# Matmuls whose results nobody reads, added to routing and to the start of the expert stages

**Trace summary.** The page is one execution under the profiler, slowest core; times in us unless marked ns, Lnnn a source line. Parts: engine busy times, 40 slices in busy tenths (PEclk is TensorE's granted clock), DMA queues, the critical chain, the costliest instruction groups (busy, mean ns, idle before and its releaser), DMA issues. The chain is left out here.

```text
span 1720.9 us, 35447 instructions
## 1 busy us (share of the span) xinstructions
PE 1322.8 (77%) x14204; PEld 857.1 (50%) x14205; DVE 664.7 (39%) x1746; ACT 405.1 (24%) x756; POOL 81.1 (5%) x99
## 2 busy tenths in 40 slices
PE   3899997887799987878863598976778696766765
PEld 2577786575455544444432476645544353333333
DVE  1777625774312211111112778078542232222123
ACT  2311113422222221222212313154122121111111
POOL 1000000000000000000002004200000000000000
PEclk8999999989899999999987699997889999899899
DMA  9586217054399999999996644461469999999997
GB/s 359 191 286 245 98 50 288 6 200 190 141 412 415 417 419 418 415 416 420 416 417 237 246 147 147 147 244 34 170 270 422 420 422 423 425 421 421 421 423 292
DMA packets 112568, 514.13 MB, mean 299 GB/s; under 512 B 13845, under 2 KB 15246, under 8 KB 96126
## 3 DMA queue, kind: packets, MB, share of 16 engines
q1 hardware_dynamic: 104066, 502.77, 72.9%
q0 software_dynamic: 8240, 10.50, 1.8%
q10 hardware_dynamic: 204, 0.07, 0.0%
HBM read 497.65 MB, written 15.60 MB: 298 GB/s over the span
## 5 line engine op out<-in xcount | busy, mean ns | idle before, releaser
L1479 PE MATMUL bank<-arena 128*32 128x256 f32 x2176 | 155.5, 438 | 120.8 <-DMA arena<-in_e_w_gu_dram 113.9
L1303 PE MATMUL bank<-arena 128*32 128x256 f32 x3008 | 186.4, 400 | 70.1 <-DMA arena<-in_e_w_gu_dram 53.0
L252 PE MATMUL bank<-place_r 128*128 128x512 f32 x512 | 206.8, 404 | 14.5 <-DVE place_r L247 10.2
L253 PE MATMUL bank<-place_r 128*128 128x512 f32 x512 | 202.5, 396 | 0.0
L254 PE MATMUL bank<-place_r 128*128 128x512 f32 x512 | 202.3, 395 | 0.0
L1303 PEld LDWEIGHTS bank<-arena 128*32 128x32 f32 x3008 | 101.4, 114 | 150.5 <-DMA arena<-in_e_w_gu_dram 58.5
L1479 PEld LDWEIGHTS bank<-arena 128*32 128x32 f32 x2176 | 73.5, 123 | 197.6 <-DMA arena<-in_e_w_gu_dram 131.5
L1357 DVE TENSOR_TENSOR arena<-arena,bank 128x128 f32<-128x128 f32 x47 | 13.5, 287 | 306.9 <-ACT arena L1376 306.9
L252 PEld LDWEIGHTS bank<-place_r 128*128 128x128 f32 x512 | 98.0, 191 | 44.9 <-issue 11.4
L1550 DVE TENSOR_TENSOR arena<-arena,bank 128x128 f32<-128x128 f32 x34 | 9.8, 287 | 260.1 <-ACT arena L1581 260.1
L254 PEld LDWEIGHTS bank<-place_r 128*128 128x128 f32 x512 | 97.8, 191 | 21.3
(11 more groups left out here) (323 smaller groups left out, 1648.1 us busy)
## 6 DMA issues: line engine op xcount, KB each, us to landing
arena<-in_e_w_gu_dram SPq DMA_DIRECT2D x128, 2048.0 KB, 30.7
arena<-in_e_w_dn_dram SPq DMA_DIRECT2D x64, 2048.0 KB, 34.3
arena<-in_ada_w_dram SPq DMA_DIRECT2D x24, 2048.0 KB, 7.9
arena<-in_m_w_in_dram SPq DMA_DIRECT2D x8, 2048.0 KB, 8.4
arena<-in_d_w_in_dram SPq DMA_DIRECT2D x6, 2048.0 KB, 7.9
ys<-S SPq DMA_DIRECT2D x1, 8192.0 KB, 34.0
ys<-arena POOLq DMA_DIRECT2D x47, 128.0 KB, 9.8
arena<-in_m_w_out_dram SPq DMA_DIRECT2D x2, 2048.0 KB, 11.7
```

The lines of the kernel that those rows point to most:

```text
L252: pe.matmul(to, lh, rl, start=start, stop=False)
L253: pe.matmul(to, ll, rh, start=False, stop=False)
L1303: last = pe.matmul(bank[1][32 * q:32 * q + 32, 0:256], lhs, w[:, :, q * P:(q + 1) * P], start=(k == 0), stop=(k == KT - 1), skip_group_che ...
L1479: last = pe.matmul(bank[1][32 * q:32 * q + 32, 0:256], lhs, w[:, :, q * P:(q + 1) * P], start=(k == 0), stop=(k == KT - 1), skip_group_che ...
```

**Starting point.**

| what | value |
|---|---|
| time, median of 3 runs | 1723.58 us (1723.3 to 1724.19) |
| the profiled execution: its time, its span | 1722.49 us, 1720.9 us |
| TensorE busy | 1322.8 us (77%) |
| mean granted clock of TensorE over the span | 0.925 of full |
| mean DMA rate over the span | 299 GB/s |
| DMA busy share, 600 to 850 us and 1310 to 1500 us (expert stages) | 1.01 to 1.03 |
| layer 0's route and first block: TensorE idle ahead of the counts, ahead of the first gather | 2.93 us, 5.55 us |
| layer 1's route and first block: the same two idle times | 0.63 us, 5.10 us |
| end of VectorE's last routing instruction, first instruction of the expert stage, layer 0 | 440.31 us, 441.38 us |
| layer 1: the same, and the first transfer that the first expert's product releases | 1258.26 us, 1259.31 us, 1271.11 us |

**Reference program.**

```python
def hier_moe(xt, grp_w, grp_b, exp_w, exp_b, w_gu, w_dn):      # xt: (512, 1024) in layer 0, (256, 1024) in layer 1
    gprob = jax.nn.softmax((xt @ grp_w).astype(F32) + grp_b.astype(F32), axis=-1)
    gp_top, g_idx = lax.top_k(gprob, 1)
    elog = ((xt @ exp_w).astype(F32) + exp_b.astype(F32)).reshape(n_tok, N_GROUPS, EXPERTS_PER_GROUP)
    elog_g = elog[jnp.arange(n_tok), g_idx[:, 0]]
    e_val, e_idx = lax.top_k(elog_g, TOP_K)
    gate = (gp_top * jax.nn.softmax(e_val, axis=-1)).reshape(-1)
    eid = (g_idx * EXPERTS_PER_GROUP + e_idx).reshape(-1)
...
    def expert_block(args):
        t_blk, e = args
        xb = xt[t_blk]
        g_, u_ = jnp.split(xb @ w_gu[e], 2, axis=-1)
        return (jax.nn.silu(g_) * u_) @ w_dn[e]
...
for each of the 2 layers i:
    x = x + mod[2] * mixer_i(modulate(rmsnorm(x)))             # i=0: mLSTM, i=1: differential attention
    x = x + mod[5] * hier_moe(modulate(rmsnorm(x)))
```

**Change tried.** A helper issues `times` products of the 128x128 identity with a 128x256 piece of the residual stream, into a PSUM bank whose contents are not read afterwards. Five of them (three in layer 1) stand ahead of the wait for the expert counts, four at the end of TensorE's part of routing, and three at the beginning of TensorE's part of either expert stage.

```diff
--- before.py
+++ after.py
@@ -1001,6 +1001,11 @@
                 row_inverses(dve, nt, std)
 
 
+    def keep_warm(pe, to, times):
+
+        for _ in range(times):
+            pe.matmul(to[:, 0:256], ident[:], X[:, 2, 0:256], start=True, stop=True)
+
     @phase
     def route(layer, tiles, prefetch):
         nt = len(tiles)
@@ -1062,6 +1067,7 @@
                 if layer:
                     pe.wait_ge(re, 4)
                     gate_rows(pe, None, layer, 5, [1], gate_mm, gate_copied, first=6)
+                keep_warm(pe, bank[2], 5 if not layer else 3)
                 pe.wait_ge(cn, 1)
                 flat = cnt.rearrange("p t n -> p (t n)")
                 pe.matmul(bank[1][:, 0:nt * NE], before[:], flat, start=True, stop=True)
@@ -1086,6 +1092,7 @@
                     pe.matmul(bank[3][:, 0:NE], bc(nb[0:NE, :], [NE, P]), ident[0:NE, 0:NE], start=True, stop=True)
                     pe.matmul(bank[3][:, NE:2 * NE], bc(nb[0:NE, :], [NE, P]), before[0:NE, 0:NE], start=True, stop=True)
                     pe.matmul(bank[3][:, 2 * NE:2 * NE + 1], bc(nb[0:NE, :], [NE, P]), ones[0:NE, 0:1], start=True, stop=True).then_inc(tbm, 1)
+                keep_warm(pe, bank[2], 4)
 
             @block.scalar
             def _(act):
@@ -1322,6 +1329,7 @@
                     with pe.Fori(0, nb) as j:
                         one_block(t0 + j, s, i)
 
+                keep_warm(pe, bank[1], 3)
                 gather(0)
                 turn_rows(0)
                 with pe.Fori(0, NE // 3) as i:
```

**After the run.** Change in run time: -0.16%.

| | before | after |
|---|---|---|
| median, 20 executions each | 1723.16 us | 1720.54 us |
| lowest to highest | 1719.95 to 1724.36 us | 1714.12 to 1722.88 us |
| profiled execution: its time, its span | 1722.49 us, 1720.9 us | 1718.7 us, 1717.1 us |
| mean granted clock of TensorE | 0.925 | 0.931 |

The kernel is faster by 2.6 us: the ratio is 0.9984 with a 95% interval of 0.9976 to 0.9992, which is 1.4 to 4.1 us. The interval is wide for so small a change, because executions of one and the same kernel differ by several us: the kernel before took 1718.41 to 1728.00 us over 35 further executions.

A forecast was written before the change was run, and what follows sets the result against it. Weight transfers wait for the first expert's gate-up product, slowed by TensorE's half clock, with at most 6.6 us to be had. Layer 0 gains 1.7 and layer 1 1.6, so 1723.6 - 3.3 = 1720.3 us, range 1716.8 to 1723.3.

The forecast's parts named there:

- the two sums behind the forecast: Gains summed per layer: 1.7 us in layer 0 and 1.6 us in layer 1, together 3.3 us.
- the products bring the clock back in layer 0: Layer 0, behind routing's table: the four added products should bring the clock back for the first gather, gaining 1.5 us there.
- the low clock costs 3.4 us in layer 0 and 3.2 us in layer 1: First gather and gate-up product of each expert stage: slowed by half clock, at most 6.6 us to be had.
- layer 0's first five products fit into the idle time: Layer 0, ahead of the counts: five products at full clock, 2.4 us, fit into 2.93 us of idle time.
- the three ahead of layer 1's counts delay routing by 0.8 us: Layer 1, ahead of the counts: three products, 1.4 us, stand in 0.63 us of idle time.
- the four behind layer 0's table may run at half clock and hold up the barrier: End of layer 0's routing: four products take 3.6 us at half clock and delay the barrier by about a us.
- layer 0 gains 1.5 (gather) + 0.6 (gate-up) - 0.4 (barrier) = 1.7: Layer 0's expert stage: us saved in first gather and first gate-up product, less the delay at the barrier.
- only a third to a half of the gate-up part comes back: First gate-up products: the clock can fall again behind the gather, so 0.6 us counted in layer 0, 1.2 in layer 1.
- the 2.0 us there: Layer 1's first gate-up product: 5.65 us for the same 64 entries, 2.0 us too much.
- Layer 1 was to gain 1.6 us: Layer 1: 1.2 plus 1.2 us gained, less 0.8 us of routing delay.
- the 1.2 forecast: Layer 1's gather and turns: about 1.2 us lost to the low clock, an estimate, counted as gained.
- all of it lies on the path: Both expert stages: weight transfers wait for the first expert's gate-up product, then run without a gap; at most 6.6 us.

**Why the prediction was right, and where it was not.**

The forecast was 3.3 us less, 1720.3 us, with a range from 1716.8 to 1723.3; measured were 2.6 us less (1.4 to 4.1) and 1720.54 us. Direction and size came out as forecast, but in part by luck: the two sums behind the forecast were too high (3.3 us where the changed stretches gained 1.3 us on the mean of five executions), and one of their steps, that the products bring the clock back in layer 0, failed.

The main cause of what the changed stretches gained: in layer 1 the added products keep TensorE at full clock until the first gather of the expert stage is through. Without them, or with products only 8 columns wide in their place, the clock fell 5.2 to 7.8 us after the start of routing's last large products (the gate products), and the first gather, which began at 10.4 us, took 1.93 or 1.94 us. With them it fell at 14.5 to 14.7 us in five executions and not before the second block in two, and the gather took 1.07 us in all seven. So it is their work that does it, not their presence. The first gate-up product, whose end releases the weight transfers, took 5.65, 5.13 and 5.26 us without wide products; with them it took 3.66 us in two executions and 5.35 in five. When the one gap that the change leaves, between the first gather's turns and the gate-up product, was filled with three more products, both layers' gate-up products took 3.66 us and the kernel was 4.6 us faster than before (ratio 0.9973, 0.9962 to 0.9984; 3.5 us between the medians). The Trainium skill, "TensorE: Matmul & The Clock Gate", Part 1, says that "the default state is throttled, and activity releases the throttle", with two states; the traces agree on the states, with 0.50 and 1.00 as the only levels.

Point by point:

- That the low clock costs 3.4 us in layer 0 and 3.2 us in layer 1, so that at most 6.6 us are to be had, was right as a bound. The best single execution gained 3.3 us in the two stretches, and filling the gap as well took 3.0 us off the two stretches.
- That layer 0's first five products fit into the idle time was right; the counts came 5.06 us after the last turns began, 5.05 before.
- That the three ahead of layer 1's counts delay routing by 0.8 us was right in kind; it was 0.5 us (3.19 us from the gate products to the counts, 2.68 before).
- That the four behind layer 0's table may run at half clock and hold up the barrier was right: 3.78 us for four and 0.8 us at the barrier. The forecast named about a us for it, but its sum took only 0.4 us.
- That the four bring the clock back for layer 0's gather was wrong. Counted from the start of the counts, the clock came back at 15.4 us with them and at 15.6 us in the kernel before, with three in place of seven products behind the table at 15.3 us, and with products 8 columns wide at 15.5 us. It had fallen at 5.1 to 5.4 us in all four. What moved was the start of the gather, which ran into the full clock at its end.
- The term "layer 0 gains 1.5 (gather) + 0.6 (gate-up) - 0.4 (barrier) = 1.7" was therefore too high. It also left out the stage's own three products. They too ran at half clock, 2.90 us, and ended 1.09 us behind the one-hot matrix that the gather waits for. The gather started 1.8 us later, counted from the counts, took 1.03 us less, and so ended 0.8 us later than before. Layer 0 gained 0.5 us on the mean of five executions, from a loss of 0.5 to a gain of 1.2, and with its products alone the kernel took the time of the one before (ratio 1.0002, 0.9992 to 1.0012).
- That only a third to a half of the gate-up part comes back was wrong in form. The product is either nearly as slow as before (5.06 and 5.35 us) or at full clock (3.66 us); in the five executions of the change layer 0 had the full clock in three and layer 1 in one. On the mean this is 1.1 us in layer 0, where 0.6 was counted, and 0.3 us in layer 1 (5.01 us against 5.35 in the three executions without wide products), where 1.2 was counted, more than half of the 2.0 us there. That layer 0's three are owed to the products is not shown: the clock had come back at 14.9 to 15.3 us in them, and no execution without products in which it came back so early was profiled.
- Layer 1 was to gain 1.6 us and gained 0.8 us on the mean. The first gather and what follows it up to the gate-up product took 3.54 us in place of 4.40, 0.9 of the 1.2 forecast; the rest is missing in the gate-up product.
- That all of it lies on the path was right. The first transfer that layer 1's product releases followed the end of that product, and the distance stayed to the end. In an execution with full clock in layer 1 it was 0.26 us behind the kernel before ahead of layer 1's routing, 2.19 us ahead of it behind the first block, and 2.43 us ahead at the last issue.

What stays open is how much of the 2.6 us comes from the changed stretches. They give 1.3 us on the mean of five executions, and the times 2.6 (1.4 to 4.1) and, measured once more, 2.1 us (0.2 to 4.1). With the products only 8 columns wide, which leave the clock of the changed stretches as it was, the kernel still took 1.5 us less than the one before, in an interval that reaches 0 (ratio 0.9991, 0.9981 to 1.0001); so the times alone do not tell the full change from that kernel. The traces show no gain elsewhere: what lies outside the two stretches took 1673.4 to 1679.6 us in the five executions of the change, 1676.8 on the mean, 1676.9 in the one profile before, and 1676.7 with the products 8 columns wide. A spread of 6 us in five executions is too wide to find the missing 1 us in them.

**What to carry to other kernels.**

Products that nobody reads pay only where the clock is still up and stays up through to the work that matters. Read first where the clock falls and comes back before the change: in layer 1 products issued ahead of the fall moved it behind the gather, in layer 0 products issued behind the fall did not bring the return forward and only delayed the gather. Ask what gap lies between them and the work, because a fall behind a second gap takes much of the gain back; three more products in it were worth about as much again here as all those before it. Price them at half clock wherever the clock has already fallen (0.95 us each here, 0.46 at full), and put them where that still fits into the idle time, since what does not fit delays the work behind it. A stretch that became faster has to be judged by its end and not by its duration. And judge such a change by the stretches it touches, over several profiles of the kernel before too: the total of one execution says more about where the clock happened to fall elsewhere.

**What the runs showed of the hardware.**

- The same layer 1 code, with the same idle times to 0.03 us from the gate products on, had its first gate-up product at 5.35 us in five executions and at 3.66 us in two, so the fall of the clock does not hang on the gap alone. It went with what came earlier: the clock had come back 5.0 us ahead of the gate products in the two, and 2.3 to 2.6 us ahead in the five. The Trainium skill, "TensorE: Matmul & The Clock Gate", Part 1, says that the clock gate observes in a rhythm of its own, which the start of the kernel does not reset; the traces agree, with these different places in one and the same code. By that, the gain of such products is in part a draw: in five executions of the full change the two stretches gained between 0 and 3.3 us.
- Work issued behind a fall did not shorten the time at half clock: from 6 to 15 us behind the start of layer 0's counts TensorE was busy for 8.17 us with the added products and for 3.45 us without them, at a granted clock of 0.50 both times, and the full clock was back at 15.4 and 15.6 us.
- A product that starts sooner can take longer: without the four half-clock products the stage began 0.8 us earlier, and its gather was 0.38 us slower (2.99 us against 2.61), because the clock came back at the same place.
- In the last heads of attention, which the change does not touch, the same eight entries took 1.06 us in one of the five executions of the full change and 1.91 or 1.92 in four.
